# Raw-token queries: the norm's factor applied behind the product, the sum of squares between the two query units

**Profile.** One profiled execution on the slowest core, in us unless ns is written; L12 is line 12 of the kernel. 1 busy time (PEld: TensorE's weight loads), 2 busy tenths in 40 slices (PEclk: granted clock), 3 DMA queues, 4 the chain that ended last, 5 costly groups with the idle time before them and its releaser, 6 DMA issues.

```text
span 1508.1 us, 29028 instructions
## 1 busy us (share of the span) xinstructions
PE 1449.3 (96%) x13015; PEld 898.4 (60%) x13015; DVE 602.8 (40%) x925; ACT 346.9 (23%) x426; POOL 219.3 (15%) x279
## 2 busy tenths in 40 slices
PE   7899999999999999999999999999899997999986
PEld 6898999999999989994333333333233332333321
DVE  5898777755556578654021210212003002102111
ACT  5543355444445453331100000000000000000001
POOL 3447379300000047200000000000000000000000
PEclk9999999999999999999999999999999999999998
DMA  9572474555564462598999999999999999999994
GB/s 264 179 218 96 126 252 163 201 188 176 188 197 144 136 217 84 196 402 351 370 412 423 425 426 425 425 426 425 426 426 425 426 427 424 425 425 426 426 424 200
DMA packets 127310, 468.08 MB, mean 310 GB/s; under 512 B 8400, under 2 KB 93392, under 8 KB 104016
## 3 DMA queue, kind: packets, MB, share of 16 engines
q1 hardware_dynamic: 124272, 464.54, 78.7%
q0 software_dynamic: 416, 1.05, 0.3%
q10 hardware_dynamic: 2496, 0.61, 0.2%
HBM read 461.98 MB, written 1.05 MB: 307 GB/s over the span
## 4 chain that ended last, share of the span: by engine, by line
PE 54%; DMA 12%; ACT 1%; DVE 1%; POOL 1%; issue 1%; DVEq 0%; SPq 0%; ACTq 0%; POOLq 0%
PE work L1207 13%; PE acc L1231 12%; PE work L813 11%; PE acc L1207 10%; DMA moe_ring<-in_moe_w_down 7%; DMA moe_ring<-in_moe_w_up 4%; PE ssm_y L1207 3%; PE acc L1156 1%; PE acc L1164 1%; PE acc L813 0%; POOL attn L2107 0%; PE work L840 0%; POOL rtmp L2195 0%; PE acc L904 0%; PE acc L1180 0%
## 5 line engine op out<-in xcount | busy, mean ns | idle before, releaser
L813 PE MATMUL work<-xs,parts 128*128 128x256 f32 x3600 | 452.7, 285 | 10.6 <-DVE parts L1579 5.4
L813 PEld LDWEIGHTS work<-xs,parts 128*128 128x128 f32 x3600 | 440.8, 190 | 15.9 <-issue 11.2
L1579 DVE TENSOR_TENSOR parts<-ring,parts 128x2048 fp32r<-128x2048 f32 x94 | 221.8, 2364 | 106.2 <-ACT parts L1307 105.9
L1207 PE MATMUL work<-moe_ring,arena 128*32 128x448 f32 x2560 | 263.6, 541 | 0.0
L1231 PE MATMUL acc<-moe_ring,arena 128*32 128x512 f32 x2240 | 246.2, 596 | 15.4 <-DMA moe_ring<-in_moe_w_down 15.3
L1207 PE MATMUL acc<-moe_ring,arena 128*32 128x448 f32 x2048 | 217.1, 542 | 12.6 <-DMA moe_ring<-in_moe_w_up 9.7
L1307 ACT ACTIVATE parts<-ring 128x2048 fp32r<-128x2048 f32 x94 | 179.2, 1910 | 85.3 <-PE work L813 61.8
L1231 PEld LDWEIGHTS acc<-moe_ring,arena 128*32 128x32 f32 x2240 | 72.4, 110 | 187.4 <-issue 163.9
L1207 PEld LDWEIGHTS work<-moe_ring,arena 128*32 128x32 f32 x2560 | 84.3, 111 | 157.8 <-issue 157.1
L1207 PEld LDWEIGHTS acc<-moe_ring,arena 128*32 128x32 f32 x2048 | 63.7, 110 | 142.2 <-issue 124.6
L2014 DVE STREAM_TRANSPOSE arena<-acc 128x768 f32<-128x768 f32 x7 | 6.9, 983 | 209.8 <-PE acc L1180 209.8
(11 more groups left out here) (334 smaller groups left out, 1111.5 us busy)
## 6 DMA issues: line engine op xcount, KB each, us to landing
moe_ring<-in_moe_w_up SPq DMA_DIRECT2D x60, 1792.0 KB, 32.3
moe_ring<-in_moe_w_gate SPq DMA_DIRECT2D x56, 1792.0 KB, 29.9
moe_ring<-in_moe_w_down SPq DMA_DIRECT2D x43, 2048.0 KB, 31.6
ring<-in_w_in SPq DMA_DIRECT2D x44, 1024.0 KB, 7.0
moe_ring<-in_moe_w_down SPq DMA_DIRECT2D x18, 1024.0 KB, 33.1
ring<-in_dense_w_gate SPq DMA_DIRECT2D x14, 1024.0 KB, 5.1
ring<-in_dense_w_up SPq DMA_DIRECT2D x14, 1024.0 KB, 5.1
ring<-in_dense_w_down SPq DMA_DIRECT2D x14, 1024.0 KB, 5.0
```

What stands on the lines that cost most here:

```text
L813: last = nc.tensor.matmul(out_ap, a, b, start=start and n == 0, stop=stop and n == len(pairs) - 1, skip_group_check=shared)
L1207: last = nc.tensor.matmul(banks[g][GRP * q:GRP * q + GRP, 0:CHUNK], x, w[k][half][:, at_col:at_col + CHUNK], start=k == 0, stop=k == KT - ...
L1579: tt(parts[:, s % PARTS, 1, :], ring[:, n % RING, :], parts[:, s % PARTS, 0, :].bitcast(F32), ALU.subtract).then_inc(lo_ready, 1)
```

**Starting point.**

| what | value |
|---|---|
| time, median of 3 (range) | 1511.45 us (1510.21 to 1514.07) |
| profiled execution: time, span | 1509.94 us, 1508.1 us |
| busy share of the span: TensorE, VectorE, ScalarE | 96%, 40%, 23% |
| one weight unit: ScalarE's rounding, VectorE's remainder (means of 94) | 1.91 us, 2.36 us |
| q1 and k0 of layer 0 together, 96 products in a row | 11.75 us |
| a pace of normalising, rounding and remainder, per token tile | 0.73 us |
| TensorE waiting between 38 and 200 us for VectorE, for GpSimd | 4.9 us, 1.6 us |
| granted TensorE clock, 17.8 to 25.4 us, and 25.4 to 39.0 us | 0.78, 1.00 |

**Reference program.**

```python
def rms_norm(x, g):
    return x * lax.rsqrt(jnp.mean(x * x, axis=-1, keepdims=True) + EPS) * g

h = x
for i in range(DEPTH):                      # DEPTH = 2
    xn = rms_norm(h, norm_mix[i])
    proj = xn @ w_in[i]                     # q, k, v, u, h, b, c, gates
    h = h + mixer(proj, ...) @ w_out[i]
    xn = rms_norm(h, norm_ffn[i])
    h = h + (swiglu(xn, ...) if i == 0 else moe_swiglu(xn, ...))
return rms_norm(h, final_norm)
```

**Patch.** Both layers now compute their queries on `hT` times the norm's gain alone ("raw" tokens, split by `raw_high` and `raw_rest`). The factor of each token, `rstd`, is applied when VectorE takes the queries out of PSUM (`scaled_queries`); before, ScalarE took them out. The sum of squares runs between q0 and q1. The normalised tokens for k0 and all later units are written over the raw parts, tile by tile, as q1 gives them free (`raw_spent`). Nine small products that filled a wait in layer 1 are gone. The order of the split weights around these steps changes with it.

```diff
-        GROUPS.append(("rms", l, 0))
-        GROUPS += [(l, *s) for s in STEPS if s[0] not in NOT_WORK]
+        GROUPS += [(l, "q", 0), ("rms", l, 0)]
+        GROUPS += [(l, *s) for s in STEPS if s[0] not in NOT_WORK and s != ("q", 0)]
...
 # TensorE
                 last.then_inc(work_done, 1)
-                if l:
-                    idle_products(9)
...
             for l in range(DEPTH):
-                sum_squares(l, 0)
...
                             if kind == "q" and t == 0:
-                                await_x(3 * l, k)
+                                await_x(X_AT[l, "raw"], k)
+                            if kind == "k" and t == 0:
+                                await_x(X_AT[l, "mix"], k)
...
+                            if kind == "q" and t == 1 and k < KT - 1:
+                                last.then_inc(raw_spent, 1)
                         last.then_inc(work_done, 1)
+                        if kind == "q" and t == 0:
+                            sum_squares(l, 0)
...
 # ScalarE
+            def raw_high(l, k):
+                act.wait_ge(h_ready, H_MIXED[l] - 4 + k // 2 + 1)
+                nc.scalar.activation(x_parts[0][:, k, :], hT[:, k, :], ACT.Copy, scale=gains[:, 2 * l, k:k + 1])\
+                    .then_inc(xs_hi_ready, 1)
+
+            def mix_high(l, k):
+                act.wait_ge(xn_ready, 2 * l * KT + k + 1)
+                if k < KT - 1:
+                    act.wait_ge(raw_spent, l * (KT - 1) + k + 1)
+                else:
+                    act.wait_ge(work_done, Group((l, "q", 1)).done)
+                nc.scalar.activation(x_parts[0][:, k, :], xnT[:, k, :], ACT.Copy).then_inc(xs_hi_ready, 1)
...
+            act.wait_ge(params_loaded, 16 * PARAMS)
             for k in range(KT):
+                raw_high(0, k)
                 square(0, 0, k)
-            splits.upto_first(1)
+            splits.upto_first(AHEAD)
             root_mean_square(0, 0)
-            x_high(xnT, xn_ready, lambda k: k + 1)
-            splits.upto_first(AHEAD)
-            act.wait_ge(params_loaded, 16 * PARAMS)
+            splits.upto(0, "q1")
+            for k in range(KT):
+                mix_high(0, k)
             nc.scalar.activation(dt, logdt[:, :], ACT.Exp).then_inc(dt_ready, 1)
...
                 if l:
                     for k in range(KT):
+                        raw_high(l, k)
                         square(l, 0, k)
+                    splits.upto(l, "q0")
                     root_mean_square(l, 0)
-                    x_high(xnT, xn_ready, lambda k: 2 * l * KT + k + 1)
+                    splits.upto(l, "q1")
+                    for k in range(KT):
+                        mix_high(l, k)
...
-                    if kind == "q":
-                        bank = arrived(Group((l, kind, t)))
-                        nc.scalar.activation(qT[:, 2 * t:2 * t + 2, :].rearrange("p t n -> p (t n)"), bank[:, :],
-                                             ACT.Copy, scale=SCALE).then_inc(q_ready, 1)
...
 # VectorE
+            def raw_rest(l):
+                for k in range(KT):
+                    dve.wait_ge(xs_hi_ready, X_AT[l, "raw"] * KT + k + 1)
+                    stt(x_parts[1][:, k, :], hT[:, k, :], gains[:, 2 * l, k:k + 1], x_parts[0][:, k, :].bitcast(F32),
+                        ALU.mult, ALU.subtract).then_inc(xs_ready, 1)
+
+            def scaled_queries(l, t):
+                bank = arrived(Group((l, "q", t)))
+                stt(qT[:, 2 * t:2 * t + 2, :], bank[:, :].rearrange("p (t n) -> p t n", n=L), SCALE,
+                    rstd[:, :].unsqueeze(1).to_broadcast([P, 2, L]), ALU.mult, ALU.mult).then_inc(q_ready, 1)
+
-            def normalise(l, part):
...
+            def normalise(l):
+                dve.wait_ge(rstd_ready, 2 * l + 1)
+                scaled_queries(l, 0)
                 for k in range(KT + 1):
                     if k < KT:
-                        stt(xnT[:, k, :], hT[:, k, :], gains[:, n, k:k + 1], rstd[:, :], ALU.mult, ALU.mult)\
+                        stt(xnT[:, k, :], hT[:, k, :], gains[:, 2 * l, k:k + 1], rstd[:, :], ALU.mult, ALU.mult)\
                             .then_inc(xn_ready, 1)
-                    if k and n < 2 * DEPTH - 1:
-                        x_rest(3 * l + 2 * part, xnT, k - 1)
+                    if k:
+                        x_rest(X_AT[l, "mix"], xnT, k - 1)
...
-            splits.upto_first(1)
-            normalise(0, 0)
+            dve.wait_ge(params_loaded, 16 * PARAMS)
+            raw_rest(0)
             splits.upto_first(AHEAD)
+            normalise(0)
 
 
             dve.wait_ge(dt_ready, 1)
...
                 if l:
-                    normalise(l, 0)
+                    raw_rest(l)
+                    splits.upto(l, "q0")
+                    normalise(l)
                 for kind, t in STEPS:
+                    if (kind, t) == ("q", 1):
+                        scaled_queries(l, t)
...
                     if unit_of(kind, t) is not None:
                         splits.upto(l, unit_of(kind, t))
```

More of the change, by code:

```diff
@@ L195, in trunk_kernel @@
     STREAM = [(0, n) for n in MIXER + DENSE] + [(1, n) for n in MIXER]
+    X_EVENTS = [(l, e) for l in range(DEPTH) for e in ("raw", "mix", "merged", "dense") if (l, e) != (DEPTH - 1, "dense")]
+    X_AT = {e: n for n, e in enumerate(X_EVENTS)}
     SPLIT = [u for u in STREAM if not u[1].startswith("br")]
@@ L493, in trunk_kernel @@
         x_spent = sem("x_spent")
+        raw_spent = sem("raw_spent")
         hi_ready = sem("hi_ready")
@@ L815, in accumulate @@
                 return last
[L817 to L821, removed]
             def sum_squares(l, part):
@@ L1004, in _ @@
                         for k in range(KT):
-                            await_x(3 * l + 1, k)
+                            await_x(X_AT[l, "merged"], k)
                             for n in range(2):
@@ L1058, in _ @@
                             if c == 0 and q == 0 and f == 0:
-                                await_x(2, k)
+                                await_x(X_AT[0, "dense"], k)
                             last = accumulate(banks[f][:, q * L:q * L + L],
@@ L1375, in _ @@
                         splits.upto(l, unit_of(kind, t))
-                    if kind == "q":
-                        bank = arrived(Group((l, kind, t)))
-                        nc.scalar.activation(qT[:, 2 * t:2 * t + 2, :].rearrange("p t n -> p (t n)"), bank[:, :],
-                                             ACT.Copy, scale=SCALE).then_inc(q_ready, 1)
-                    elif kind in ("h", "b"):
+                    if kind in ("h", "b"):
                         bank = arrived(Group((l, kind, t)))
@@ L1691, in _ @@
                 if l:
-                    normalise(l, 0)
+                    raw_rest(l)
+                    splits.upto(l, "q0")
+                    normalise(l)
                 for kind, t in STEPS:
+                    if (kind, t) == ("q", 1):
+                        scaled_queries(l, t)
                     if (kind, t) == ("gB", KT - 2):
                         splits.upto(l, unit_of(kind, t))
-                        x_rest(3 * l + 1, merged, 0)
+                        x_rest(X_AT[l, "merged"], merged, 0)
                     if (kind, t) == ("gB", KT - 1):
-                        x_rest(3 * l + 1, merged, 1)
+                        x_rest(X_AT[l, "merged"], merged, 1)
                     if (kind, t) == ("wo", 0):
                         for k in range(2, KT):
-                            x_rest(3 * l + 1, merged, k)
+                            x_rest(X_AT[l, "merged"], merged, k)
                     if unit_of(kind, t) is not None:
@@ L1799, in _ @@
                                 for k in range(KT - 2, KT):
-                                    x_rest(2, xnT, k)
+                                    x_rest(X_AT[0, "dense"], xnT, k)
                                 for k in range(KT - 3, KT):
```

**After the run.** New time over old: 1.0090, so slower.

| | before | after |
|---|---|---|
| time, median of 4 (range) | 1510.83 us (1510.17 to 1514.07) | 1524.73 us (1524.08 to 1527.61) |
| profiled execution: time, span | 1509.94 us, 1508.1 us | 1527.61 us, 1525.8 us |

The change makes the kernel slower by 13.9 us: the ratio is 1.0090, with a 95% interval of 1.0078 to 1.0103. The profiled execution after was the slowest of its four; its span is 17.7 us longer, 3.8 more than the medians differ.

A forecast was written before the change was run, and what follows sets the result against it. The prediction took TensorE, 96% busy over the span, as the bound, so delay at a layer's head lasts. Layer 0's 11.0 us less layer 1's 0.5 gave 10.5 on 1511.45: 1522 us, range 1517 to 1526.

The forecast's parts named there:

- VectorE's chain: Layer 0, VectorE: state-space parameters move from 28.44 to 35.3 us to behind the normalising, 40.0 to 46.9; the main cost.
- the first query unit: Layer 0, TensorE: starts at 20.2 us, 2.4 us later than before, and takes again about 7.5 us.
- the start of the rounding of the raw tokens: Layer 0, ScalarE: rounding of eight raw tiles, between their squares, begins about 10 us, before the first weight split.
- The eight tiles with their squares: Layer 0, ScalarE: rounding about 0.42 us a tile and squares 0.32 each, delaying the first weight split to near 16.
- the second key unit: Layer 0, TensorE: gets the second scaled queries and key weight remainders at 50.0 us, 11.0 us later than 38.98.
- a gain of 0.5 us: Head of layer 1, which has no such chain: second key unit starts near 491.6 against 492.0, 0.5 us gained.
- The strongest way to the other side: TensorE's 6.5 us of later waiting in layer 0 absorbs delay, layer 1 gains 1.2: 1514.8 us; same had chance 0.07.

**Why the prediction was right, and where its terms were off.**

The main cause of the slowdown is the order of work in layer 0, in engines that each run one program in order. Before TensorE can use a unit of weights, ScalarE rounds it and VectorE takes the remainder, and the change put other work ahead of these steps. Moving a chain of small parameter operations on VectorE (with ScalarE's functions for it) ahead of the root and the normalising, and nothing else, took the changed kernel from 1524.73 to 1515.80 us: 8.9 of the 13.9 us lost. Moving the first weight split ahead of the rounding of the raw tokens, and nothing else, gave 1518.03: 6.7 us. With both the kernel took 1514.43 us, 10.3 us less; 3.5 us over the kernel before stay. With the change in layer 1 alone it took 1510.36, against 1510.95 before in the same series, so none of the loss lies there.

- The prediction said that VectorE's chain, which had run beneath the products, would come to stand between the normalising and the remainder of the second key weights. It did: the trace shows the chain from 42.96 to 49.81 us, the scaled queries at 49.73, the remainders from 50.34, and the key unit at 52.77 after a wait of 6.70 us. The Trainium skill, "TensorE: Matmul & The Clock Gate", section "Architectural detail: the array is 16× 32×32, not 1× 128×128", calls the queues of ScalarE and VectorE strictly first in, first out. The trace agrees: the remainder waited though its rounded part had been ready since 37.3 us.
- It said that the first query unit would start 2.4 us later, at 20.2. It started at 22.85, 5.0 us later. The term that failed is the start of the rounding of the raw tokens, put at "about 10 us" without a row for it: ScalarE waited 3.24 us for the last of the parameters to land, until 12.88. The eight tiles with their squares then took 5.65 us, close to the 5.9 reckoned.
- It put the second key unit at 50.0, 11.0 us later than before; it came at 52.77, 13.79 later. Of the 2.8 us between the two, 2.7 are those of the late start: from there it reckoned 29.8 us and 29.9 were measured, as the first unit ran 8.25 us instead of 7.5 and the steps behind it were a little shorter than reckoned.
- It did not count the clock at that unit. After standing idle for 6.70 us, TensorE ran it in 8.61 us, with a granted clock of 0.50 for most of it; with the chain moved ahead it waited 1.40 us and took 5.99, at 1.00. That is 2.6 us more. The size varies: with only the weight split moved ahead the wait was 6.69 us and the unit took 7.36. The Trainium skill, "TensorE: Matmul & The Clock Gate", section "What's actually happening", gives 1.2 GHz as the clock of the idle state. The trace agrees: the granted clock read 0.50 at 49 us, in the wait.
- It gave layer 1 a gain of 0.5 us; the two traces show 1.3 (33.86 us instead of 35.15 around the head of the layer), and 33.85 in the run with the change in layer 1 alone. The step that was off is the start of the second key unit there, put at 491.6 against 492.0, which is 0.4. Its own terms end earlier: from 469.8, a query unit, 3.6 us of squares' products and two more units (5.9 us each) end at 491.1. Less the 15.8 us by which layer 1 was reached later, the unit came at 490.6 (494.48 + 11.86 - 15.78): the raw queries started at 469.6, and the squares' products held the next unit up by 3.3 us.
- The strongest way to the other side was that later waits in layer 0 would swallow the delay. They did not: TensorE was 13.8 us later than before at the start of the second key unit, 16.4 at its end (61.38 against 44.98), and still 15.8 at the end of the layer.

So the forecast of 10.5 us came out at 13.9: by rows 13.8, plus 2.6 of the clock, less 0.6 absorbed and 1.3 of layer 1, which is 14.5 (14.4 where the experts' products begin) in the one execution that was profiled. The direction and the mechanism held, the range (1517 to 1526) holds 1524.73, and the misses of the start (2.7 us) and the clock (2.6) lie on one side, with layer 1 (0.8) against them. That the time still lies inside, 1.3 us under the upper end, is in part luck.

What stays open: the 3.5 us left with both moves. In that run's trace the second key unit came 5.9 us later than before (44.88 against 38.98), though the first query unit started 1.0 us earlier. The squares' products, which before had run while TensorE waited for its first unit, stand between the query units and cost 2.0 us more than the wait that was there; TensorE then waits 3.25 us for normalised tokens, and the second query unit and the first key unit take 1.8 us longer. VectorE's chain holds the tokens up: it starts at 27.48, behind three weight remainders, and ends at 34.34, after the root was ready (34.08), so an earlier root alone would not have shortened that wait. A chain ahead of some of these remainders was not tried.

**What to carry to other kernels.**

Taking a factor out of the way of the first product helps only if the work that took its place fits in front of that product: here the raw rounding pushed the first weight split back, and the wait for all parameters came with it. When a step is moved later in one engine's program, look at what else stands behind it there, even what has nothing to do with the change: the costliest item was a chain for another branch, which lost its free place beneath the products. Moving a step also moves its cost: the sum of squares had run where TensorE was waiting anyway, and now takes its time between two units. And a wait of some us on TensorE can be dearer than its length: behind 6.70 us the next unit took 2.6 us longer, behind 6.69 us in another run 1.4, behind 1.40 us nothing.

**What the runs showed of the hardware.**

In the first query unit after the change, the granted clock in the records does not tell the pace. Stretches of the first query unit, after the change (the record reads 1.00 throughout) and then before it, both with TensorE's busy us, products, clock, DMA share and GB/s:

```profile
24.00:25.00 1.00, 1.00 (x7) 1.00 1.10 349
27.00:28.00 1.00, 1.00 (x7) 1.00 1.18 297
29.00:30.00 1.00, 1.00 (x11) 1.00 1.08 344
```

```profile
19.00:20.00 1.00, 1.00 (x7) 0.50 1.08 346
21.00:22.00 1.00, 1.00 (x6) 0.50 1.12 326
23.00:24.00 1.00, 1.00 (x11) 1.00 1.08 331
```

After the change 7 products a us run under a recorded 1.00, as before 6 or 7 under a recorded 0.50, and 11 a us follow in both. So the count of products, not the clock column, shows that the unit began at the lower pace and took 8.25 us where a unit in steady flow takes 5.9.

The clock can also fall once the work has resumed. With the chain and the weight split both moved ahead, TensorE stood idle for 3.25 us, until 36.80, with a record of 1.00; the record reads 0.50 from 38 to 40, amid the products of the first key unit, of which 6 and 7 a us ran there, and 1.00 again from 41, with 11.

Rounding a tile with the gain as a scale for each partition took ScalarE 0.49 us, without it 0.42. Squaring a tile, also without such an operand, took 0.40. The Trainium skill, "ScalarE: Activation LUTs", section "What ACT_TABLE_LOAD costs", states about 93 ns for each such operand; this trace shows 0.07 us against the rounding and 0.09 against the squaring.
